# Second block: gate products and half of the input projection as three passes of high and low halves, with the lows written over the weights

## What was changed

The slabs z1, z2 and z3 (hf, hi, hg, pz, sq) and the eight gate slabs become 44 units of one tile each. For each unit ScalarE copies the weights to fp32r into one of four high buffers in place 1 of the ring, VectorE writes the weights less their high over the weights themselves, and TensorE makes three passes. u is split once, with its low half in the buffer that held the merged sum, which moves. The other slabs of the mixer go through the three places that are left. The remaining slabs of the input projection (z0, z4, z5), the branches, the scores and the levels stay plain f32. The transposed probabilities take the place of the probabilities.

```diff
+HIGHS = 1
+PLACES2 = ([2, 3, 0, 2, 3, 0, 2, 3, 0, 2, 3, 0, 2, 3, 2, 3, 0, 2, 0] + [(3, HIGHS, 2, 0)[i % 4] for i in range(17)])
...
+        self.ring1 = Ring(self.sem, "ring1", SLABS1, [(RING1_FIRST + i) % RING2 for i in range(len(SLABS1))])
+        self.ring2 = Ring(self.sem, "ring2", SLABS2, PLACES2)
+        self.ring2.before["ff1"] = "gate2_1"
...
         self.decay, self.qd = half(4, 0), half(4, 1)
         self.kd, self.att = half(5, 0), half(5, 1)
         self.prob = [pair(12, i) for i in range(4)]
-        self.prob_t = [pair(13, i) for i in range(4)]
+        self.prob_t = self.prob
         self.hi, self.hg, self.pz, self.sq = (pair(6, i) for i in range(4))
         self.sk = K.A(7, T)
         self.sv = K.tiles(7, TT, ADH, 256)
...
-        self.merged = K.rowbuf[:, :].rearrange("p (k t) -> p k t", k=DT)
+        self.merged = K.tiles(2, DT)
         self.pool_w = K.wf[:, :].rearrange("p (g d) -> p g d", g=2)
+class MidSplit:
+    UNITS = ([("z1", i, f"hf{i}") for i in range(4)] + [("z2", 2 + i, f"hg{i}") for i in range(2)]
+             + [("z2", i, "hi1") for i in range(2)] + [("z3", i, g) for i, g in enumerate(("pz0", "pz1", "sq0", "sq1"))]
+             + [(f"gate{g}_{half}", i, f"gate{g}_{4 * half + i}") for g, half in
+                ((1, 0), (1, 1), (3, 0), (3, 1), (0, 0), (0, 1), (2, 0), (2, 1)) for i in range(4)])
+    DEPTH = 4
+    def __init__(self, K):
+        self.K = K
+        whole = lambda a: a.rearrange("p (k t) -> p k t", k=DT)
+        self.u = whole(K.parts(13)), whole(K.rowbuf_parts[:, :])
+        self.highs = K.ring_parts[:, HIGHS * SLOT_COLS:(HIGHS + 1) * SLOT_COLS].rearrange("p (k n) -> p k n", k=DT)
+    def of(self, slab):
+        return [n for n, u in enumerate(self.UNITS) if u[0] == slab]
+    def part(self, n, low):
+        slab, i, _ = self.UNITS[n]
+        if not low:
+            return self.highs[:, :, n % self.DEPTH * P:(n % self.DEPTH + 1) * P]
+        at = self.K.ring2.slot(slab) * SLOT_COLS
+        return self.K.ring_parts[:, at:at + SLOT_COLS].rearrange("p (k n) -> p k n", k=DT)[:, :, i * P:(i + 1) * P]
+    def high(self, L, n):
+        slab, i, _ = self.UNITS[n]
+        src = self.K.slab(self.K.ring2.wait_landed(L.eng, slab))[:, :, i * P:(i + 1) * P]
+        if n >= self.DEPTH:
+            self.K.banks2.wait_full(L.eng, self.UNITS[n - self.DEPTH][2])
+        L.done(L.eng.activation(self.part(n, 0), src, ACT.Copy), self.K.sem("mid_high"))
+    def low(self, L, n):
+        slab, i, _ = self.UNITS[n]
+        src = self.K.slab(self.K.ring2.slot(slab))[:, :, i * P:(i + 1) * P]
+        L.eng.wait_ge(self.K.sem("mid_high"), n + 1)
+        L.done(L.eng.tensor_tensor(self.part(n, 1), src, self.part(n, 0).bitcast(F32), ALU.subtract),
+               self.K.sem("mid_low"))
...
             ins = pe.matmul(ps[:, b, 0:T], w[:, k, m * P:(m + 1) * P], x[:, k, :], start=(k == 0), stop=(k == DT - 1))
         ins.then_inc(B.full[b], 1)
     R.last_group["z0"] = "hq3"
-    pe_slab_tiles(K, pe, B, R, "z1", names("hf", 0, 4), x)
+    mid = MidSplit(K)
+    pe.wait_ge(S("mix_low"), 1)
+    def split_tiles(slab, some=range(4)):
+        for n in mid.of(slab):
+            group = mid.UNITS[n][2]
+            if mid.UNITS[n][1] not in some:
+                continue
+            b = B.take(pe, group)
+            pe.wait_ge(S("mid_low"), n + 1)
+            w = mid.part(n, 0), mid.part(n, 1)
+            for k in range(DT):
+                m = three_passes(pe, ps[:, b, 0:T], [p[:, k, :] for p in w], [p[:, k, :] for p in mid.u], k == 0, k == DT - 1)
+            m.then_inc(B.full[b], 1)
+        R.last_group[slab] = group
+    split_tiles("z1")
     def rows(w, name, c, n):
...
         R.last_group[slab] = f"br{i}_{DT - 1}"
-    pe_slab_tiles(K, pe, B, R, "z2", names("hg", 0, 2), x, first=2, last=False)
+    split_tiles("z2", (2, 3))
     level(0)
-    rows(K.slab(R.slot("z2")), "hi", 0, 256)
+    at, first = R.slot("z2") * SLOT_COLS, 6 % mid.DEPTH * P
+    w = mid.highs[:, :, first:first + T], K.ring_parts[:, at:at + SLOT_COLS].rearrange("p (k n) -> p k n", k=DT)[:, :, 0:T]
+    pe.wait_ge(S("mid_low"), 8)
+    for t in range(TT):
+        b = B.take(pe, f"hi{t}")
+        for k in range(DT):
+            m = three_passes(pe, ps[:, b, 0:T], [p[:, k, t * P:(t + 1) * P] for p in mid.u], [p[:, k, :] for p in w],
+                             k == 0, k == DT - 1)
+        m.then_inc(B.full[b], 1)
     R.last_group["z2"] = "hi1"
     level(1)
-    pe_slab_tiles(K, pe, B, R, "z3", names("pz", 0, 2) + names("sq", 0, 2), x)
+    split_tiles("z3")
     level(2)
     pe_slab_tiles(K, pe, B, R, "z4", names("iq", 0, 3), x, first=1, last=False)
     w = K.slab(R.slot("z4"))
...
         evac(f"mk{m}", V.mk[:, m, :])
     for t in range(TT):
         evac(f"mv{t}", V.mv[:, t, :])
+    mid = MidSplit(K)
+    act.wait_ge(S("u"), 2 * TT)
+    L.done(act.activation(mid.u[0], V.u, ACT.Copy), S("mix_high"))
     act.wait_ge(S("lb_below"), 1)
     L.done(act.activation(V.stat(0, HH), V.stat(0, HH), ACT.Exp), S("lb_exp"))
+    for n in range(4):
+        mid.high(L, n)
     for h in range(HH):
         evac(f"hq{h}", V.qf[:, h, :], ACT.Silu)
     for h in range(HH):
         evac(f"hf{h}", V.logf[:, h, :], ACT.Sigmoid)
+        mid.high(L, 4 + h)
     act.wait_ge(S("forget"), 1)
...
     L.done(act.activation(K.A(3, 1024, 1024), K.A(3, 1024, 1024), ACT.Ln), S("log_forget"))
...
     level_exp(0)
     for m in range(2):
         evac(f"hg{m}", V.hg[:, m, :], ACT.Silu)
+        mid.high(L, 8 + m)
     for t in range(TT):
         evac(f"hi{t}", V.hi[:, t, :])
+    for n in (10, 11):
+        mid.high(L, n)
     level_exp(1)
     for m in range(2):
...
     evac("sk", V.sk)
     for t in range(TT):
         evac(f"sv{t}", V.sv[:, t, :], cols=slice(0, ADH))
+    for n in (12, 13):
+        mid.high(L, n)
     level_exp(3)
     evac("iq3", V.iq[:, 3, :])
     evac("ik", V.ik)
+    for n in (14, 15):
+        mid.high(L, n)
     for t in range(TT):
         evac(f"iw{t}", V.iw[:, t, :], scale=IH ** -0.5, cols=slice(0, IH))
     for m in range(2):
...
             if n >= GATES:
                 act.wait_ge(S("merged"), n - GATES + 1)
             evac(f"gate{i}_{m}", V.gate[n % GATES], ACT.Sigmoid)
+            if n + 16 < len(MidSplit.UNITS):
+                mid.high(L, n + 16)
     level_exp(4)
...
             dve.sem_inc(S("u"), 1)
+    mid = MidSplit(K)
+    def lows(a, b):
+        for n in range(a, b):
+            mid.low(L, n)
     lb, keep = V.stat(0, HH), V.stat(HH, HH)
     lbl = K.v("lb", 0, HH)
     tt(lb, lbl, lbl, ALU.max)
...
     for h in range(HH):
+        if h > 1:
+            lows(2 + h, 3 + h)
         B.wait_read(dve, f"hf{h}")
         sg = V.logf[:, h, :]
         ts(V.key[:, h, :], sg, -1.0, 1.0, ALU.mult, ALU.add)
...
     for h in range(HH):
         B.wait_read(dve, f"hq{h}")
     dve.sem_inc(S("decayed"), 2)
-    def softmax(name, masked):
+    lows(6, 8)
+    def softmax(name, masked, between=(0, 0)):
         mx = V.stat(8, 2 * AH)
         for h in range(AH):
             b = B.wait_full(dve, f"{name}{h}")
...
             dve.sem_inc(S(f"{name}_below"), 1)
+        lows(*between)
         for h in range(AH):
...
         top = V.stat(16, 8)
         for t in range(TT):
+            lows(32 + 2 * t, 34 + 2 * t)
             for i in range(NSEL // 8):
                 src = V.score if i == 0 else V.work
                 L.done(dve.max(top, src[:, t, :]), step)
...
     decay_level(0)
+    lows(8, 10)
     add_level(LEVELS - 1)
+    lows(10, 12)
     for n in range(LEVELS - 1):
         add_level(n)
         if n < LEVELS - 2:
             decay_level(n + 1)
+            lows(*((12, 12), (12, 14), (14, 16), (16, 20), (20, 24))[n])
     dve.sem_inc(S("att_done"), 1)
...
     pooling()
+    lows(24, 28)
...
     indexer()
-    softmax("ms", False)
+    softmax("ms", False, (28, 30))
     merge(1)
+    lows(30, 32)
     for m in range(2):
         r = V.relu2[:, m, :]
         dve_rstd(K, L, B, f"ho_ms{m}", r)
         stt(r, r, K.v("hg_g", m), V.hg[:, m, :], ALU.mult, ALU.mult)
         tt(V.ya[:, m, :], V.ya[:, m, :], r, ALU.mult, S("ya"))
     keep_largest()
+    lows(36, 38)
     merge(3)
-    softmax("ss", True)
+    lows(38, 40)
+    softmax("ss", True, (40, 42))
+    lows(42, 44)
     merge(0)
     merge(2)
     sp = Split(K)
...
-    z = K.tiles(2, TT, D)
+    z = K.tiles(8, TT, D)
...
```

More of the change, by code:

```diff
@@ L51 @@
 RING1_FIRST = 2
-RING2_FIRST = 2
 SHARED_COLS = 8 * 2048 + (RING - RING2) * SLOT_COLS
@@ L163, with __init__ @@
 class Ring:
[L167 to L175, removed]
+    def __init__(self, sem, name, slabs, places):
+        self.slabs, self.places, self.last_group = slabs, dict(zip(slabs, places)), {}
+        self.landed = {s: sem(f"{name}_landed{s}") for s in sorted(set(places))}
+        self.count, self.before, last = {}, {}, {}
+        for s, place in zip(slabs, places):
+            self.before[s] = last.get(place)
```

(32 more changed lines are left out.)

## What the kernel has to compute

```python
u = rms_norm(h, norm_mix_pre[l])
z = u @ w_in[l]
(hq, hf, hi, hg, pz, sq, sk, sv, iq, ik, iw, mq) = jnp.split(z, split_pts, axis=-1)
y_a = hgrn2_mixer(hq, hf, hi, hg, lb_all[l], hgrn_norm[l])
y_b = pool_mixer(pz, pool_w[l], pool_scale[l])
y_c = dsa_mixer(sq, sk, sv, iq, ik, iw)
...
y_m = mem_attention(mq, mk, mv)
merged = None
for bi, y in enumerate((y_a, y_b, y_c, y_m)):
    term = jax.nn.sigmoid(u @ w_gate[l, bi]) * (y @ w_branch[l, bi])
    merged = term if merged is None else merged + term
h = h + rms_norm(merged @ w_out[l], norm_mix_post[l])
```

## The kernel as it stood

| what | value |
|---|---|
| time, median of three (lowest to highest) | 1813.21 us (1812.77 to 1814.25) |
| the profiled execution: its time, its span | 1812.17 us, 1810.4 us |
| busy TensorE, VectorE, ScalarE | 82%, 33%, 21% |
| first slab of the input projection starts | 1292.62 us |
| product of the merged branches with w_out starts | 1580.33 us |
| first product of the feed-forward part | 1617.52 us |

### One profiled run, no edit

One profiled execution on the slowest core, in us unless ns is written; L12 is line 12 of the kernel. 1 busy time (PEld: TensorE's weight loads), 2 busy tenths in 40 slices (PEclk: granted clock), 3 DMA queues, 4 the chain that ended last, 5 costly groups with the idle time before them and its releaser, 6 DMA issues.

```text
span 1810.4 us, 20807 instructions
## 1 busy us (share of the span) xinstructions
PE 1483.9 (82%) x8462; PEld 977.3 (54%) x8462; DVE 598.2 (33%) x1036; ACT 373.5 (21%) x544; POOL 0.7 (0%) x6
## 2 busy tenths in 40 slices
PE   7999879986677667766767667766999999989998
PEld 7879867631233223321333123322788878859997
DVE  3686973311011101110111101110352557544664
ACT  3465111200001001010000000100321332245543
POOL 0000000000000000000000000000000000000000
PEclk9999989998898888888888889888999989999999
DMA  9433428499999999999999999999632321465540
GB/s 319 164 141 116 158 92 324 163 417 428 428 429 428 429 429 428 429 429 428 429 428 429 429 429 429 428 429 424 246 130 73 130 92 51 174 229 186 187 163 24
DMA packets 91633, 530.17 MB, mean 293 GB/s; under 512 B 6690, under 2 KB 13986, under 8 KB 66996
## 3 DMA queue, kind: packets, MB, share of 16 engines
q1 hardware_dynamic: 91264, 528.63, 72.0%
q10 hardware_dynamic: 308, 0.71, 0.1%
HBM read 528.27 MB, written 1.05 MB: 292 GB/s over the span
## 4 chain that ended last, share of the span: by engine, by line
PE 58%; DMA 29%; DVE 9%; issue 2%; ACT 1%; DVEq 0%; SPq 0%; ACTq 0%
PE psum L347 15%; DMA shared<-in_w 15%; DMA ring<-in_w 14%; PE psum L1127 7%; PE psum L1145 6%; PE psum L429 5%; PE psum L431 5%; PE psum L430 5%; PE psum L1178 4%; DVE arena L814 3%; PE psum L1169 2%; PE psum L655 2%; PE psum L1735 2%; DVE shared L1941 1%; PE psum L1550 1%
## 5 line engine op out<-in xcount | busy, mean ns | idle before, releaser
L429 PE MATMUL psum<-parts 128*128 128x256 f32 (+1 forms) x744 | 228.4, 307 | 7.9 <-DVE parts L507 6.9
L431 PE MATMUL psum<-parts 128*128 128x256 f32 (+1 forms) x744 | 226.7, 305 | 0.0
L430 PE MATMUL psum<-parts 128*128 128x256 f32 (+1 forms) x744 | 226.6, 305 | 0.0
L347 PE MATMUL psum<-arena,ring 128*128 128x256 f32 x960 | 214.9, 386 | 11.2 <-DMA ring<-in_w_in 10.8
L347 PEld LDWEIGHTS psum<-arena,ring 128*128 128x128 f32 x960 | 184.9, 194 | 38.0 <-issue 12.4
L1145 PE MATMUL psum<-ring,arena 128*32 128x512 f32 x1024 | 143.5, 697 | 63.3 <-DMA ring<-in_w 63.3
L1145 PE MATMUL psum<-shared,arena 128*32 128x512 f32 x1024 | 134.1, 653 | 51.9 <-DMA shared<-in_w 39.0
L1346 DVE TENSOR_TENSOR shared<-shared,psum 128x512 f32<-128x512 f32 x16 | 11.0, 688 | 436.6 <-PE psum L1145 436.6
L429 PEld LDWEIGHTS psum<-parts 128*128 128x128 f32 x744 | 143.6, 193 | 19.0 <-issue 10.5
L1127 PE MATMUL psum<-arena 128*128 128x128 f32 x512 | 126.2, 411 | 26.2 <-DVE arena L1331 26.2
L431 PEld LDWEIGHTS psum<-parts 128*128 128x128 f32 x744 | 143.6, 193 | 5.5
(11 more groups left out here) (241 smaller groups left out, 1318.7 us busy)
## 6 DMA issues: line engine op xcount, KB each, us to landing
shared<-in_w SPq DMA_DIRECT2D x96, 2048.0 KB, 35.3
ring<-in_w SPq DMA_DIRECT2D x96, 2048.0 KB, 35.4
ring<-in_w_in SPq DMA_DIRECT2D x18, 2048.0 KB, 9.1
ring<-in_w_ffn_gate_up SPq DMA_DIRECT2D x11, 2048.0 KB, 8.1
ring<-in_w_gate SPq DMA_DIRECT2D x8, 2048.0 KB, 8.1
ring<-in_w_ffn_down SPq DMA_DIRECT2D x5, 2048.0 KB, 7.7
ring<-in_w_out SPq DMA_DIRECT2D x4, 2048.0 KB, 9.5
ring<-in_w_gla_out SPq DMA_DIRECT2D x2, 2048.0 KB, 8.7
```

Of the source, the lines that this page charges most:

```text
L347: m = pe.matmul(o, weights[k], acts[k], start=(k == 0), stop=(k == n - 1 and bias is None))
L429: pe.matmul(out, w[0], x[0], start=start, stop=False)
L430: pe.matmul(out, w[0], x[1], start=False, stop=False)
L431: return pe.matmul(out, w[1], x[0], start=False, stop=stop)
```

## A guess before measuring

The second block's mixer stage was taken as bound by TensorE almost everywhere. Slab gains of about 10 to 12 us, less 2 to 3 us for the clock, summed to about 9 us less: 1804 us, range 1796 to 1812.

## Timing with the edit

The kernel now needs 0.8% more time.

| | before | after |
|---|---|---|
| time, median of four (lowest to highest) | 1813.01 us (1812.77 to 1814.25) | 1827.8 us (1824.68 to 1830.69) |
| the profiled execution: its time, its span | 1812.17, 1810.4 us | 1824.68, 1822.8 us |
| first slab of the input projection (z0) starts | 1292.62 us | 1290.53 us |
| product with w_out starts | 1580.33 us | 1590.92 us |
| between the two | 287.71 us | 300.39 us |

The kernel became slower: ratio 1.008, 95% interval 1.0059 to 1.0101. The stage between z0 and the product with w_out is 12.7 us longer in the profiled executions. z0 began 2.1 us earlier in the profile of after.

The account below looks back on a forecast made before the run.

Parts of the forecast that it names:

- The saving on TensorE: Second block's mixer stage: a slab takes 11.5 us in three passes instead of 14.08; eleven slabs save about 28 us.
- The first seven slabs: First three slabs gain 1 us instead of 7, gates up to pooling 2, gates of branches 3 and 0 some 7.
- The last four slabs: Gates of branches 3 and 0 gain some 7 us, less 2.5; last gates 5, less 2.5 in the second softmax.
- The charge for the first softmax: Subtractions inside the first softmax take 2.5 us off the gain of the gates of branches 3 and 0.
- The strongest way to the other side: About 30 of 44 subtractions wholly on VectorE's dependent chain, 37 us against 28 saved, giving 1822 us; slower 0.10.
- The clock: Granted clock 0.50 (1.2 GHz) after waits; new stalls at the levels and second softmax cost 2 to 3 us.

## Looking back

### Why the prediction was wrong

The prediction was 1804 us, nine less than before; the change took 1827.8 us, 14.8 more than the 1813.01 measured beside it.

**Main cause.** The three-pass products are shorter as forecast, but the subtractions that make the low halves stand in VectorE's program ahead of work that TensorE waits for, above all between the first softmax and the second. With all 44 subtractions left out the kernel took 1794.5 us: VectorE's part of the split costs 33 us, and without it the shorter products bring 18.6 us. With the last four of them moved behind the sum of branch 0, and nothing else changed, it took 1815.7 us, 12 us less by the medians; 8.2 us of that show in the profile where the order was changed.

**The saving on TensorE: right.** The prediction took 14.08 us for a plain slab and 11.5 for one in three passes; the slab read in the trace after takes 11.4 us.

**The first seven slabs (part of the input projection, gates of branches 1 and 3): the waits right, the gain up to the pooling not shown.** The prediction gave them about 1 us at the levels, 2 up to the pooling and 2.5 for the last of those gates, because the decay levels and the pooling on VectorE end later. With only these seven in three passes the kernel took 1807.9 us, 5.2 less than the 1813.1 before, close to that sum. As expected, TensorE then waited about 3 us at each of two levels and 8.6 us behind the pooling, where it had waited 0.45 and 2.36. But the match is in part luck. From z0 to the products behind the pooling it took 157.5 us before, 157.9 in the changed kernel and 155.9 with only these seven split, though the last two are the same program up to there: the granted clock fell in the one and not in the other (rows in the last section). With the clock's fall, as before had it, the 3 us up to the pooling are absent.

**The last four slabs (gates of branches 0 and 2): the step that failed.** The prediction gave their products 10 us less and charged only 2.5 us in each softmax for two subtractions, so a gain of 5 us. With only these four in three passes the kernel took 1830.1 us, a loss of 17. The charge for the first softmax was right: its transposes waited 4.9 us instead of 2.3. Three things were left out of the sum behind it.

First, the subtractions between the softmaxes. Sixteen belong to these slabs, and fourteen of them stand on VectorE between the end of the first softmax and the sum of branch 0, which frees the banks that the second softmax's transposes need. 14 x 1.25 = 17.5 us were added, and 4 us of waiting for copies, to a chain with less slack than that. These are rows of VectorE's timeline from the sum behind the first softmax to the sum of branch 0, of before and then of after:

```profile
1489.56 0.42 DVE L2013 TENSOR_TENSOR rowbuf<-psum,shared 128x256 f32<-128x256 f32 x1
...
1498.44 1.75 DVE L443 RECIPROCAL shared<-shared 128x256 f32<-128x256 f32 x1 [3.98 <-ACT shared L437]
...
1525.45 0.42 DVE L2013 TENSOR_TENSOR shared<-psum,shared 128x256 f32<-128x256 f32 x1 [3.85 <-PE psum L347]
...
1550.26 0.42 DVE L2013 TENSOR_TENSOR shared<-psum,shared 128x256 f32<-128x256 f32 x1
```

```profile
1487.82 0.42 DVE L2116 TENSOR_TENSOR arena<-psum,shared 128x256 f32<-128x256 f32 x1
...
1496.70 1.75 DVE L450 RECIPROCAL shared<-shared 128x256 f32<-128x256 f32 x1 [1.36 <-ACT shared L444]
...
1563.36 0.42 DVE L2116 TENSOR_TENSOR shared<-psum,shared 128x256 f32<-128x256 f32 x1
```

Before, VectorE stood 3.85 us in this stretch waiting for the products of branch 3, which went to nothing, and 4.0 us (1.4 after) for ScalarE's square roots, so 6.5 us to give. The chain grew from 60.7 to 75.5 us: 17.5 + 4 - 6.5 = 15. Before, its end had also lain 3.5 us ahead of the transposes (1550.68 and 1554.17 us), so about 11.5 us of the growth reached TensorE, and 11.5 us is what the trace shows lost between the softmaxes.

Second, the place of a subtraction's input. It waits for ScalarE's copy, and in the second softmax the copy stands behind four exponentials, a table load and a read-out. VectorE stood 3.60 and 0.36 us for it. The prediction priced the subtraction at its 1.23 us and not at the place of its input in the other engine's program. The table load takes 1.28 us. The Trainium skill, page "ScalarE: Activation LUTs", section "What ACT_TABLE_LOAD costs", states about 1283 ns for the load, and the trace agrees; it states a further drain of about 1380 ns for each switch, which this trace does not show here: the load begins as the last exponential ends (1548.61 us) and the read-out follows 1.30 us later, so the measurement decides.

Third, the banks. The transposes of the second softmax did not wait for the probabilities alone. They take banks in turn, so two more subtractions set ahead of the sum of branch 0 delayed them as well. That is why moving four instructions past that sum brought the transposes 8.2 us forward.

**The strongest way to the other side** was named in the prediction, subtractions on VectorE's dependent chain, at 1822 us. It was the right mechanism with too small a chance, one in ten. Its price, 37 us against 28, left out the waits for the copies.

**The clock** was charged 2 to 3 us. It is lower in the mixer stage after, a mean of 0.93 of full against 0.97 before (1290 to 1600 us in both profiles). It is not the main cause: the kernel without subtractions has 0.95 there and is the fastest, and between the softmaxes the lost time is added up above from VectorE's work and waits. Behind the second softmax it takes part: its transposes took 3.98 us at a mean granted clock of 0.61 (1563.90 to 1568.30 us), and 1.91 before, where the clock was at 1.00 (1554.17 to 1559.50 us). How much of the loss the clock makes in all was not isolated.

### What to carry to other kernels

Before work is added to an engine that runs in order, follow that engine's chain between the two points where the bottleneck waits for it, and compare the sum of all additions there with its idle time in that stretch, not with its busy share of the whole kernel: VectorE was busy 33% of the span, yet in the stretch that mattered it had 6.5 us to give, and 3.5 more before TensorE would notice, where 21.5 were put. For each added instruction ask two things: where its input stands in the producing engine's program, and which bank or buffer the instruction behind it would have freed. Here the same four instructions, set behind the sum that frees the banks, let TensorE go on 8.2 us earlier.

### What the hardware showed unexpectedly

The granted clock differed between executions of the same instructions. These are stretches from 92 to 104 us behind the start of z0: of before, of after, and of the kernel with the last four gate slabs plain (columns as in the earlier trace rows; the granted clock is the number before the DMA share).

```profile
1384.62:1396.62 12.00, 12.00 (x56) 10.25 (x55) 0.00 (x0) 0.74 (x3) 0.00 (x0) 0.72 0.00 0
```

```profile
1382.53:1394.53 12.00, 12.00 (x56) 10.17 (x55) 4.81 (x4) 3.66 (x8) 0.00 (x0) 0.72 0.00 0
```

```profile
1384.71:1396.71 12.00, 12.00 (x71) 10.18 (x70) 5.25 (x5) 4.68 (x8) 0.00 (x0) 1.00 0.00 0
```

The kernel with four subtractions moved also has 1.00 there. The three changed kernels are the same up to the pooling, and TensorE was busy throughout in all profiles. Before and in after the clock fell to its lower level (1.2 GHz) during products of only eight columns; the other two ran these products as well and stayed at the upper level (2.4 GHz). From the start of those products to the next level it took 13.9 us in after and 10.6 in the other two. 1.4 us of this difference are offset earlier in the stage, so that 2 us are left at the pooling. A difference of 2 us between two single profiles is therefore not yet the work of a change.

The feed-forward part begins behind the same wait of 4.9 us in both kernels and its products are not changed, but its first 3.5 us ran at another clock. Stretches of before, and then of after:

```profile
1612.87:1617.50 4.63, 3.67 (x16) 3.21 (x17) 3.52 (x5) 2.39 (x4) 0.00 (x0) 0.55 1.05 390
1617.50:1621.00 3.50, 3.48 (x29) 3.50 (x30) 0.69 (x1) 0.25 (x1) 0.00 (x0) 1.00 1.06 391
```

```profile
1623.47:1628.10 4.63, 3.67 (x16) 3.21 (x17) 3.52 (x5) 2.38 (x4) 0.00 (x0) 0.50 1.05 392
1628.10:1631.60 3.50, 3.48 (x16) 3.50 (x17) 0.69 (x1) 0.01 (x1) 0.00 (x0) 0.50 1.07 396
```

Before, the clock was back at its upper level (2.4 GHz) as the products began; after, they ran at the lower one (1.2 GHz) for the first 3.5 us and longer. From the start of the transposes to the end of the span it is 197.5 us before and 199.3 after, so some 1.8 of the 12.5 us between the two profiled executions may lie outside the changed stage, in where the clock's fall and rise happened to lie.
